# An order of its own for each engine, quartered tiles and band matrices on GpSimd in a 4-layer hybrid encoder

**Trace summary.** One profiled execution on the slowest core, in us unless ns is written; L12 is line 12 of the kernel. 1 busy time (PEld: TensorE's weight loads), 2 busy tenths in 40 slices (PEclk: granted clock), 3 DMA queues, 4 the chain that ended last, 5 costly groups with the idle time before them and its releaser, 6 DMA issues.

```text
span 2648.1 us, 47392 instructions; the slowest of 8 cores (2602.2 to 2648.1 us)
## 1 busy us (share of the span) xinstructions
PE 2305.2 (87%) x15104; PEld 1336.7 (50%) x15104; DVE 1259.8 (48%) x2955; ACT 1023.1 (39%) x2966; POOL 270.5 (10%) x430
## 2 busy tenths in 40 slices
PE   4887998789999878878999999897899878987896
PEld 3444544334445444544455555554455546654564
DVE  4422665553353226665534434665534423755435
ACT  5533444432332333443234244444234233443333
POOL 1000011000003000100000200110000300110003
PEclk9998999889999989999999999999999988998998
DMA  8548657534765675664387678675387677674464
GB/s 222 120 60 111 112 113 120 97 66 108 205 170 109 87 103 104 117 112 80 58 205 189 143 105 141 109 125 99 60 194 200 126 88 113 125 131 87 92 149 163
DMA packets 346288, 325.47 MB, mean 123 GB/s; under 512 B 234368, under 2 KB 294208, under 8 KB 343488
## 3 DMA queue, kind: packets, MB, share of 16 engines
q0 software_dynamic: 42080, 141.63, 33.9%
q1 hardware_dynamic: 303968, 180.82, 28.8%
HBM read 356.12 MB, written 61.81 MB: 158 GB/s over the span
## 4 chain that ended last, share of the span: by engine, by line
PE 60%; DVE 11%; DMA 11%; ACT 9%; issue 7%; SPq 1%; DVEq 0%; ACTq 0%; POOL 0%; POOLq 0%
PE ps L991 31%; PE ps L1158 10%; PE ps L1163 9%; DMA hx<-hx 6%; DMA ud<-za 2%; ACT hx L1257 2%; DVE hx L1560 2%; DVE negm L1539 2%; PE ps L1142 1%; DMA za<-ud 1%; PE ps L1117 1%; ACT th L1315 1%; PE ps L1005 1%; DVE gt L1457 1%; ACT th L1235 1%
## 5 line engine op out<-in xcount | busy, mean ns | idle before, releaser
L991 PE MATMUL ps<-hx,ring 128*128 128x512 bf16 (+9 forms) x7328 | 1371.1, 345 | 26.8 <-DVE hx L1396 16.6
L991 PEld LDWEIGHTS ps<-hx,ring 128*128 128x128 bf16 x7328 | 713.5, 100 | 592.9 <-issue 67.0
L1257 ACT ACTIVATE hx<-ps,negm 128x192 bf16<-128x192 f32 x608 | 249.7, 417 | 416.0 <-DVE negm L1539 415.7
L1158 PE MATMUL ps<-gy,ring 128*128 128x448 bf16 (+4 forms) x1536 | 306.0, 334 | 0.0
L1163 PE MATMUL ps<-gy,ring 128*128 128x512 bf16 (+6 forms) x1536 | 299.8, 337 | 1.8 <-DVE gt L1457 1.8
L1539 DVE TENSOR_REDUCE negm<-ps 128x2 f32<-128x386 f32 (+1 forms) x308 | 169.3, 553 | 215.1 <-PE ps L1058 214.5
L1656 DVE TENSOR_TENSOR za<-ps,za 128x512 f32<-128x512 f32 (+6 forms) x192 | 112.4, 585 | 304.1 <-PE ps L1163 300.3
L1158 PEld LDWEIGHTS ps<-gy,ring 128*128 128x128 bf16 x1536 | 147.7, 97 | 115.9
L1163 PEld LDWEIGHTS ps<-gy,ring 128*128 128x128 bf16 x1536 | 143.5, 97 | 116.5 <-issue 5.0
L1330 ACT ACTIVATE hx<-za,par 128x448 bf16<-128x448 f32 (+4 forms) x144 | 94.2, 654 | 275.9 <-DVE za L1656 275.9
L1235 ACT ACTIVATE th<-ps 128x512 f32<-128x512 f32 (+6 forms) x192 | 97.9, 510 | 245.9 <-PE ps L991 243.1
(11 more groups left out here) (184 smaller groups left out, 2409.4 us busy)
## 6 DMA issues: line engine op xcount, KB each, us to landing
ring<-w_in_r POOLq DMA_DIRECT2D x152, 512.0 KB, 7.1
ring<-w_out_r POOLq DMA_DIRECT2D x64, 512.0 KB, 6.2
ring<-w_mkv_r POOLq DMA_DIRECT2D x32, 512.0 KB, 8.0
xscr<-za SPq DMA_DIRECT2D x48, 256.0 KB, 2.7
xscr<-za SPq DMA_DIRECT2D x48, 232.0 KB, 6.1
za<-xb SPq DMA_DIRECT2D x8, 1024.0 KB, 12.5
za<-xscr SPq DMA_DIRECT2D x32, 256.0 KB, 6.0
za<-xscr SPq DMA_DIRECT2D x32, 232.0 KB, 5.1
```

The source lines that it names most:

```text
L991: mm = e.matmul(ps[:, 0:n], lhsT=wt[:, 128 * k:128 * k + 128], rhs=hT[:, k, t0:t0 + n], start=k == 0, stop=k == KC - 1)
L1158: e.matmul(ps[:, 0:nm], lhsT=w, rhs=y, start=False, stop=False)
L1257: x = e.activation(out=P[b][:, o:o + 192], in_=ps[:, 1 + 192 * kv:193 + 192 * kv], func=AF.Exp, bias=negm[b][:, q:q + 1], scale=1.0, accum ...
```

**Old kernel.**

| | us |
|---|---|
| measured, median of 3 | 2645.77 |
| the profiled execution, its own span | 2648.1 |
| spans of its 8 cores | 2602.2 to 2648.1 |
| TensorE busy | 2305.2 (87%) |
| VectorE busy | 1259.8 (48%) |
| ScalarE busy | 1023.1 (39%) |
| GpSimd busy | 270.5 (10%) |

**Computes.**

```python
def mixer_layer(x, conv_left, swa_fn, mem_k, mem_v, norm_g, w_in, conv_w, conv_b,
                conv_ln_g, conv_ln_b, w_pw, b_pw, w_out):
    h = rms_norm(x, norm_g)
    z = h @ w_in                       # D = 2048 -> 38 units of 128 columns
    a_val, a_glu, a_gate, bq, bk, bv, b_gate, cq, c_gate = jnp.split(z, pts, axis=-1)
    u = a_val * jax.nn.sigmoid(a_glu)
    conv_in = jnp.concatenate([conv_left, u], axis=1)
    c = causal_dwconv(conv_in, conv_w, conv_b)                    # width 31
    c = jax.nn.silu(layer_norm(c, conv_ln_g, conv_ln_b))
    y_a = (c @ w_pw + b_pw) * jax.nn.silu(a_gate)
    o_b, new_k, new_v = swa_fn(bq, k, v)                          # window of 3 chunks of 64
    y_b = o_b * jax.nn.silu(b_gate)
    y_c = mem_attention(cq, mem_k, mem_v) * jax.nn.silu(c_gate)   # 4 heads, 256 tokens
    y = jnp.concatenate([y_a, y_b, y_c], axis=-1) @ w_out
    return x + y, new_conv, new_k, new_v

def reference(...):
    for l in range(4):
        mk, mv = rms_norm(mem_prompt, mem_norm_g[l]) @ w_mem_kv[l]   # split in two
        hp, ... = mixer_layer(hp, ...)    # 2 x 4096 frames
        hs, ... = mixer_layer(hs, ...)    # 8 x 16 frames, with caches
    return rms_norm(hp, final_norm_g), rms_norm(hs, final_norm_g), caches...
```

**Modification.**

`make_plan` is replaced by a chart of steps, each with an engine, an estimated duration, a rank and the steps that it depends on. A list scheduler walks it and gives each engine an order of its own, and a PSUM bank to each step, from eight banks with a limit per kind. Each projection and output tile is four steps of four contraction blocks. The output projection contracts the memory blocks first, then the convolution, then the window heads. CT runs on GpSimd, the zeroing memsets on VectorE. A gate's last multiply ("gm") is a step of its own. In layer 0 the first RMSNorm's two passes on VectorE and six small scalings on ScalarE become 16 scalar_tensor_tensor of one block each, k and v have six tiles, and the units are taken tile by tile. Layer 3's output tiles are cut at 960 and 1344, and its final scaling gives VectorE three blocks in four.

```diff
-        out += [N(0), N(1), N(2), P(12, 0), N(3), P(13, 0), N(4), P(12, 1), ...
+    for i in range(n):
+        out += [("p", l, m, i) for m in kv + q[:3] if i < len(tiles_of(l, m))]
...
-    items.sort(key=lambda it: it[0])
-    return [ev for _, ev in items], units
...
-PSUM_OF = {"p": (0, 1, 2), "o": (0, 1, 2, 5, 6), "S": (3, 4), "MS": (3, 4), "VT": (5, 6), ...
+BANKS_HELD = {"main": 5, "score": 3, "conv": 2, "side": 2}
+REACH = {PE: 0.23, ACT: 0.14, DVE: 0.16, POOL: 0.16}
+LATE = 1.0
+LATE_DMA = 2.0
...
+class Chart:
+    def add(self, eng, ev, took, rank, after=(), bank=None, frees=None, th=None, ...):
+    def run(self):
+        # of the waiting steps of each engine: the one that can start first,
+        # and among those that can start at once the one of lowest rank
...
+        for q in range(4):
+            add(PE, ev + (q,), took, (5, n, q), aft, bank="main" if q == 0 else None)
...
+            add(PE, ("AV", l, ch), mm(512, 3) if nj == 4 else mm(128, 4), (1, a), aft + ..., bank="side")
...
+            add(POOL, ("CT", l, gp), 3.3, (2, gp), aft)
+            aft = [(POOL, ("CT", l, gp), LATE), (SP, ("CR", l, gp // 4), LATE_DMA)] + ...
+            add(PE, ("CV", l, gp), mm(n, 10), (0, gp), aft, bank="conv")
...
+                aft = [(DVE, ("LT", l, k, 3), 0.4), (POOL, ("wp", l), LATE_DMA), ...]
+                add(PE, ("PW", l, k, m), mm(w8, 4), (0, k, m), aft, bank="side")
...
-            for ev in plan:
+            for ev in order[PE]:          # and so for each engine
...
-                    e.tensor_tensor(out=toe[gp % 2], in0=maskJ[:]..., in1=w..., op=ALU.mult)   # VectorE
+                    g.tensor_tensor(out=toe[gp % 2], in0=maskJ[:]..., in1=w..., op=ALU.mult)   # GpSimd
...
-                    e.tensor_tensor(out=dst, in0=s, in1=r.unsqueeze(1).to_broadcast([128, KC, n]), op=ALU.mult).then_inc(n_h, 1)
+                    for k in range(KC):
+                        g = par[0][:, 16 + k:17 + k] if mem else par[0][:, k:k + 1]
+                        x = dv.scalar_tensor_tensor(out=dst[:, k, :], in0=s[:, k, :], scalar=g, in1=r, op0=ALU.mult, op1=ALU.mult)
```

More of the change, by code:

```diff
@@ L217, in tiles_of, with tile_at @@
 def tiles_of(l, m):
-    return kv_tiles(l) if m in (12, 13) else conv_tiles(l) if m < 8 else out_tiles(l)
+    if m in (12, 13):
+        return kv_tiles(l)
+    if l == 0 and m in EARLY:
+        return pairs([128, 256, 384, 576, 832, 1088, W])
+    return conv_tiles(l) if m < 8 else out_tiles(l)
+def tile_at(l, m, token):
+    return [i for i, (a, n) in enumerate(tiles_of(l, m)) if a <= token][-1]
 def conv_len(l):
     return (1440 - 128 * l) // 8 + 6
-NORM_BLOCKS = [0, 1, 2, 3, 4, 5, 6, 7, 8, 9, 10, 11, "s", "m0", "m1"]
 def rows_of(x):
@@ L250, in main_events @@
     out = []
[L251 to L259, removed]
+    n = len(kv_tiles(l))
+    for i in range(n):
+        out += [("p", l, m, i) for m in kv + q[:3] if i < len(tiles_of(l, m))]
     for i in range(3):
@@ L271, in main_events, with early_events @@
             out += [("p", l, m, i) for m in batch]
[L272 to L284, removed]
+    return out + seq_o(l)
+def early_events():
+    ev = [(t0 + n, m, i) for m in EARLY for i, (t0, n) in enumerate(tiles_of(0, m))]
+    return [("p", 0, m, i) for end, m, i in sorted(ev)]
@@ L287, in unit_of, with seq_o, mm @@
+def seq_o(l):
+    return [("o", l, m, i) for m in range(11) for i in range(3)] + [("o", l, m, i) for i in range(3) for m in range(11, 16)]
 def unit_of(ev):
     return {"p": "in", "mkv": "mkv", "o": "wo"}[ev[0]], ev[1], ev[2]
-def make_plan():
-    seq, start, end = [], {}, {}
-    now = 0.0
-    for l in range(L):
[L296 to L301, removed]
+def mm(cols, n=1):
+    return n * (cols / 2400 + 0.0026)
@@ new lines, in on_act, with on_dve, half_of_conv, __init__ @@
+def on_act(cols, n=1):
+    return n * (0.075 + 0.00084 * cols)
+def on_dve(cols, n=1):
+    return n * (0.065 + 0.00104 * cols)
+def half_of_conv(l, hf):
+    return 2 * ((conv_len(l) - 10) // 4) + 6 * hf
+BANKS_HELD = {"main": 5, "score": 3, "conv": 2, "side": 2}
[3 more added lines that the diff above has]
+class Chart:
+    def __init__(self):
+        self.steps = {}
+    def add(self, eng, ev, took, rank, after=(), bank=None, frees=None, th=None, th_free=None, moves=None):
+        self.steps[eng, ev] = (took, rank, [a for a in after if a is not None], bank, frees, th, th_free, moves)
+    def run(self):
+        steps = self.steps
+        left, users, ready = {}, {}, {}
+        for key, st in steps.items():
+            own = [a if len(a) == 2 else a[:2] for a in st[1 + 1]]
+            left[key] = len(own)
+            ready[key] = 0.0
+            for a in own:
+                users.setdefault(a, []).append(key)
+        lags = {key: {(a[0], a[1]): (a[2] if len(a) > 2 else 0.0) for a in st[2]} for key, st in steps.items()}
+        for a in users:
+            assert a in steps, (a, users[a][:2])
+        waiting = {e: [] for e in (PE, ACT, DVE, POOL, SP)}
+        for key, n in left.items():
+            if n == 0:
+                waiting[key[0]].append(key)
+        free = dict.fromkeys(waiting, 0.0)
+        order = {e: [] for e in waiting}
+        begun, ended = {}, {}
+        banks = [["", 0.0] for _ in range(8)]
+        holds = {}
+        used = [0] * 8
+        bank_of = {}
+        th_n, th_done, th_of = 0, {}, {}
+        pipe = 0.0
+        n_left = len(steps)
+        def bank_time(cls, t):
+            times = sorted({t} | {b[1] for b in banks if t < b[1] < 1e9})
+            for s in times:
+                busy = sum(1 for b in banks if b[0] == cls and b[1] > s)
+                if busy < BANKS_HELD[cls] and any(b[1] <= s for b in banks):
+                    return s
+            return 1e9
+        while n_left:
+            best = None
+            for e, keys in waiting.items():
+                pick = None
+                for key in keys:
+                    st = steps[key]
+                    s = max(free[e], ready[key])
+                    if pick is not None and s > pick[0] + 1e-9 and s > free[e] + 1e-9:
+                        continue
+                    if st[3]:
+                        s = bank_time(st[3], s)
+                    if st[5] and th_n >= 2:
+                        s = max(s, th_done.get(th_n - 2, 1e9))
+                    cand = (s, st[1], key)
+                    if pick is None or (max(s, free[e]) < pick[0] - 1e-9) or (s <= pick[0] + 1e-9 and st[1] < pick[1]):
+                        pick = cand
+                if pick and (best is None or pick[0] < best[0]):
+                    best = pick
+            s, _, key = best
+            assert s < 1e8, ("stuck", {e: ks[:6] for e, ks in waiting.items()}, banks)
+            e = key[0]
+            took, rank, after, bank, frees, th, th_free, moves = steps[key]
+            waiting[e].remove(key)
+            order[e].append(key[1])
+            begun[key] = s
+            end = s + took
+            free[e] = end
+            if bank:
+                open_ = [i for i in range(8) if banks[i][1] <= s]
+                i = min(open_, key=lambda i: banks[i][1])
+                banks[i] = [bank, 1e9]
+                name = bank_name(key[1])
+                holds[name] = i
+                bank_of[name] = (i, used[i])
+                used[i] += 1
+            if th:
+                th_of[key[1]] = th_n
+                th_n += 1
+            if moves:
+                size, fixed = moves
+                begin = max(end + fixed * 0.6, pipe)
+                pipe = begin + size
+                end = pipe + fixed * 0.4 + 0.3
+            ended[key] = end
+            if frees:
+                banks[holds[frees]][1] = end + 0.15
+            if th_free:
+                th_done[th_of[th_free]] = end + 0.15
+            n_left -= 1
+            for u in users.get(key, ()):
+                lag = lags[u][key]
+                if u[0] != e and not moves:
+                    lag += REACH[e]
+                ready[u] = max(ready[u], end + lag)
+                left[u] -= 1
+                if left[u] == 0:
+                    waiting[u[0]].append(u)
+        return order, bank_of, th_of, begun, ended
@@ L302, in make_plan, with bank_name, chart @@
+def bank_name(ev):
+    return ev[:-1] if ev[0] in ("p", "o") else ("LS", ev[1]) if ev[0] == "Sp" else ev
+def chart():
+    c = Chart()
+    add = c.add
+    seq, n_of = [], {}
+    for ev in early_events():
+        seq.append(ev)
+    for l in range(L):
+        seq += main_events(l)
     units = []
     for ev in seq:
-        if ev[0] != "nb" and unit_of(ev) not in units:
+        if unit_of(ev) not in units:
             units.append(unit_of(ev))
-    last = {unit_of(ev): ev for ev in seq if ev[0] != "nb"}
@@ L332, in make_plan @@
[L332 to L349, removed]
-            else:
[L351 to L401, removed]
-        for k in range(4):
[L403 to L417, removed]
@@ new lines, in chart, with last_step @@
```

(222 more changed lines are left out.)

1020 lines of the change are left out of this document (603 added, 417 removed).

**Predicted.** The prediction took TensorE to bound the kernel and summed 2646 - 149 (idle time) - 10 (clock) + 20 (band matrices on GpSimd) to about 2507 us, with 2420 to 2620 us as the range.

**Effect.** Run time went down by 6.7%.

The kernel after the change took 2477.42 us, the median of 5 runs (2465.11 to 2517.96), against 2647.72 before. The ratio is 0.9331, with a 95% interval of 0.9281 to 0.9381. The profiled execution spans 2463.6 us where the one before spanned 2648.1: 184.5 us less. In some executions a group of cores ran slower at a lower granted clock; the medians hold them and the ratios do not, so for the whole tiles (median 2513.18 us) and the band matrices on VectorE planned anew (median 2619.8 us) only the ratio and the profiled execution are to be read.

A forecast was written before the change was run, and what follows sets the result against it.

The forecast's parts named there:

- TensorE's four largest waits: Pointwise matmuls 73.8 us, attention-value matmuls 73.6, scores 33.0, convolution 21.4: 202 us of idle time, blamed on one common list.
- 110 us from the pointwise and the attention-value matmuls: Three quarters of TensorE's 147 us of waits at these matmuls, for VectorE and the transposing DMA, were to go.
- 20 us from the scores' banks: Of the 33 us that TensorE's scores wait for ScalarE to free a bank, 20 were to go.
- The quarters: Quarters of a projection tile, between which TensorE can put a matmul with late input; no size of their own.
- the margins: One or two microseconds planned before a TensorE matmul whose input may be late; no size of their own.
- 5 us from the convolution: Of the 21 us that TensorE's convolution waits for its inputs, 5 were to go.
- 8 us at the start: Of TensorE's 38.3 us of idle time in the first 60 us, 8 were to go; loading stays the bound.
- 6 us in the tail: At the kernel's end, 6 us of TensorE's idle time were to go.
- 10 us from a higher clock: Denser TensorE work was to raise the granted clock and give back perhaps 10 us more.
- 20 us lost to the band matrices on GpSimd: GpSimd at 2.6 to 3.8 us per matrix, near the pace of the convolution's inputs, may cost 20 us of new waits.
- The way to the other side: GpSimd slowed beside VectorE to 7.5 us per band matrix, convolution late in four layers, about 2690 us; slower given 0.06.

**Why the prediction was right in its total and wrong in its terms.**

The kernel took 2477 us where 2507 was forecast, inside the range. The main cause of the 170 us is the one the forecast named: each engine has an order of its own. With TensorE's order unchanged and the other four engines put back into one common list, the kernel took 2614.1 us, a ratio to the kernel before of 0.9893 against the change's 0.9331; about five sixths of the gain were gone. ScalarE then stood 396 us before the attention's exponentials instead of 162, and TensorE stood 70 us for squares of 0.47 us each that lay behind them. This shows that the gain needs the own orders; it does not show that they would give five sixths without TensorE's new order, and only one common list was tried.

- **The forecast called TensorE's four largest waits waits of one common list**, and placed the gain on TensorE's side: it would no longer stand at a matmul whose input is late while projections lie ready. Half of this step failed. In the run with one common list, where TensorE keeps its new order, the pointwise matmuls wait 16.5 us for VectorE (73.8 before), and the convolution and the scores' wait for the exponentials are gone; the common list alone had not made these waits. Yet that run gains only 1.1%, with whatever the band matrices cost in it, for others came in their place: 70 us for the squares (8.6 before) and 35 us for scores held up by ScalarE's evictions. What stood at the head of the queue there was ScalarE and VectorE, and TensorE lost its time through them.
- **110 us from the pointwise and the attention-value matmuls** was oversized. The pointwise wait fell by 62 us (73.8 to 12.1), the attention-value wait by 10 (73.6 to 63.8) on the slowest cores and not at all over the eight (mean 51.9 before, 54.2 after). The second waits for transposing DMAs, whose median from issue to landing rose from 5.0 to 6.4 us and whose longest rose from 23.9 to 28.7. The new order of steps did not make these transfers faster. That the transfers slow each other more because the kernel packs them closer is my reading and was not tried. I should have counted that wait as one on the DMA.
- **20 us from the scores' banks** was 31 (33.0 to 1.7), and with no more than three banks for the projections and two for the scores the time stayed the same, ratio 0.9357 (0.929 to 0.9425), and so did the wait (0.9). More banks were not what removed it. The quarters (0.9354 without them, 0.9265 to 0.9443) and the margins (0.9317 without them, 0.9279 to 0.9355), which the forecast listed beside the orders, are worth nothing that can be told apart from these runs.
- **5 us from the convolution** was 15 (21.4 for its inputs to 6.1 in all), **8 us at the start** 9.5, **6 us in the tail** 1.7. The loading of the first 60 us stayed the bound there, at a DMA share of 0.93.
- **10 us from a higher clock** was undersized: TensorE's busy time fell by 34.5 us. The granted clock rose from 0.955 to 0.967 in the mean; an estimate from these two, 2305.2 us less 2305.2 x 0.955 / 0.967, gives 29 of the 34.5 us to it. With the band matrices alone moved back to VectorE the idle time was 168.6 us, the clock 0.972 and the busy time 2254.1 us. But less idle time did not always bring more clock: with one common list the idle time was 313.8 us against 342.9 before, and the clock 0.949 against 0.955. What sets it is left open.
- **20 us lost to the band matrices on GpSimd** was less than half of the price and by the wrong way. GpSimd's multiply took 2.34 us each, with 2.33 to 2.40 as its spread, so the forecast 2.6 to 3.8 was too high. But VectorE paid: its scalings of the memory probabilities went from 287 to 508 ns in the mean, those of the attention from 267 to 294, and 53 us of work taken from it left it 45 us busier. With the band matrices alone put back on VectorE, under the same plan, the kernel took 2424.5 us, ratio 0.9158 (0.9129 to 0.9187) against 0.9331: 1.7% of the time before, some 46 us. Both scalings were back at 286 and 267 ns, VectorE's other work took 88.9 us less, and TensorE had 24.3 us less idle and 16.6 less busy time. The forecast looked at GpSimd's pace beside VectorE and not at VectorE's beside GpSimd. Which of VectorE's slowed steps costs the kernel its time is not shown: with the tiles taken whole the scalings of the memory probabilities took 323 ns in the mean, and the kernel was no faster for it. A second way is possible too, as GpSimd also issues the weight loads and TensorE's wait for weights fell from 11.9 to 4.3 us when the band matrices left it.
- **The way to the other side** (band matrices of 7.5 us each, about 2690 us) did not come: no multiply was longer than 2.4 us.

In sum: the forecast had 149 us of idle time gained, 20 lost and 10 from the clock, 139 us net. The two profiled executions show 150 us of idle time (62 + 10 + 31 + 15 + 9.5 + 2 as above, some 130, and 20 in others, most of it the 18.6 us by which the pointwise matmuls' remaining waits fell), with the price of the band matrices already taken off it, and 34.5 us of busy time: 184.5 us. The named terms were 43 us too large (the two waits and the tail) and 23 us too small (scores, convolution, start). That the total came within 30 us is in part luck: errors of both signs met, and a gain that was larger than forecast (174 us of idle time and 51 of busy time with the band matrices on VectorE) covered a price of theirs that was larger too.

**What to carry to other kernels.**

When one engine feeds several users from one queue, look for the engine that stands at the head of a late step, also when it is not the bottleneck: here ScalarE, busy for 38% of the time, and the engines beside it cost TensorE 121 us of idle time (313.8 against 192.9) for standing in the wrong order. Give each engine the order in which its own inputs come, before spending effort on banks, margins or finer tiles, none of which could be told from nothing here.

Before an elementwise operation goes from VectorE to GpSimd to relieve it, compare VectorE's mean durations with and without: the work moved was 53 us, and four groups of short operations grew by 84 us (18.5 + 37.2 for the two kinds of scalings, 15.5 + 12.4 for two additions of eight columns).

**What the runs showed of the hardware.**

Short operations of VectorE are held back by a multiply of GpSimd. A group of four bf16 scalings of 256 columns took 0.87 us alone and 4.32 us when two of GpSimd's multiplies (2.34 us each) fell on it. The single scaling had a median of 281 ns, a mean of 508 and a longest of 5107 ns, and means of 284 to 287 ns in each kernel without those multiplies:

```profile
L2024 DVE TENSOR_SCALAR zb<-zb,mrec x168: 268/281/5107, 354.1 to 2232.0; 128x256 bf16<-128x256 bf16 x152, 16x256 bf16<-16x256 bf16 x16
```

The additions of eight columns beside them went from 170 to 364 ns and back to 166 with the band matrices on VectorE. The Trainium skill, GPSIMD Engine Reference, section Specifications, says that GpSimd shares its SBUF interfaces with VectorE, with contention when VectorE runs in a 2-port mode or reads two SBUF inputs; the trace agrees that the two hold each other up, with the 5107 ns above for a scaling and the additions for steps with two inputs. Here the delay was VectorE's: the band multiplies kept within 2331 to 2399 ns, where VectorE took 0.82 us for the same multiply.

The delay can fall on GpSimd as well. In the kernel before, four of its f32 multiplies of 512 columns began inside a group of VectorE's additions and took 9.41 us; four others with almost nothing beside them took 4.03. First GpSimd, then VectorE:

```profile
806.59 9.41 POOL L765 TENSOR_TENSOR za<-za,par 128x512 f32<-128x512 f32 x4 [14.62 <-DMA za<-memb]
...
834.02 4.03 POOL L765 TENSOR_TENSOR za<-za,par 128x512 f32<-128x512 f32 x4
```

```profile
804.32 9.79 DVE L1673 TENSOR_TENSOR hx<-hx,za 128x1856 bf16<-128x1856 bf16 x4 [1.48 <-ACT za L1349]
```
